# The norm's factor per token at the attention's head, applied behind the projections

## The diff under test

The inputs `hq` and `hk` are made without the factor per token: ScalarE makes `hq` block by block beside the squares, VectorE makes `hk` when the last block is added. The sums of squares (32 equal rows) are copied, turned to one value per token by TensorE after the first sample projection, and their root and reciprocal taken per token (`rms_tok`, `rstd_tok`, 128 by 3). The factor then enters the squares of the samples and units, the factor per head (one more product each), and the copies of the values. The semaphore counts of the later mixture of experts follow.

```diff
         rows_lo, rows_hi, first_turned = eps_set, wr_made, ws_turned
+        hq_made, HQ = ss0_by_dve, 1
         gate_out, up_out, down_out = (pair_of(n) for n in ["gate_out", "up_out", "down_out"])
...
                             .then_inc(hx_made, 1)
+                    if n == 1:
+                        nc.scalar.activation(hq[:, k, :], xT[:, k, :], ACT.Copy, scale=gains[:, G_B, k:k + 1])\
+                            .then_inc(hq_made, 1)
                 if n == 1:
-                    act.wait_ge(ss_out, 2)
-                    nc.scalar.activation(rms[:, :], PB[2][:, 0:T], ACT.Sqrt, bias=eps[:, 0:1], scale=1.0 / D)\
-                        .then_inc(rms_made, 1)
+                    act.wait_ge(lg_out, 2)
+                    nc.scalar.activation(rms_tok[:, 0:2], PB[7][:, 0:2 * by_token:by_token], ACT.Sqrt, bias=eps[:, 0:1],
+                                         scale=1.0 / D)
+                    nc.scalar.activation(rms_tok[0:NS, 2:3], PB[7][0:NS, 2 * by_token:2 * by_token + 1], ACT.Sqrt,
+                                         bias=eps[0:NS, 0:1], scale=1.0 / D).then_inc(rms_made, 1)
                 else:
-                    act.wait_ge(lg_out, n // 2 + 1)
+                    act.wait_ge(lg_out, n + 1)
                     nc.scalar.activation(rms_tok[:, 0:2], PB[2][:, 0:2 * by_token:by_token], ACT.Sqrt, bias=eps[:, 0:1],
...
             square_and_root(0, sqB, a_added, 0)
-            moe(0, lambda: square_and_root(1, sqB, moe_done, 0))
+
+            def open_attention():
+
+                square_and_root(1, sqB, moe_done, 0)
+                act.wait_ge(rstd_made, 2)
+            moe(0, open_attention)
 
...
                     last = nc.scalar.activation(parts[m][0:NS, h // 4, (h % 4) * HD:(h % 4 + 1) * HD], banks[h // 4][0:NS, (h % 4) * HD:(h % 4 + 1) * HD],
-                                                ACT.Square, accum_out=ss_s[0:NS, m, h:h + 1])
+                                                ACT.Square, scale=rstd_tok[0:NS, 2:3], accum_out=ss_s[0:NS, m, h:h + 1])
                 last.then_inc(samp_ss, 1)
...
                     last = nc.scalar.activation(junk_u[:, h, :], PB[u % 2][:, h * HD:(h + 1) * HD], ACT.Square,
-                                                accum_out=ss_u[:, u % 2, h:h + 1])
+                                                scale=rstd_tok[:, unit(u)[2]:unit(u)[2] + 1], accum_out=ss_u[:, u % 2, h:h + 1])
                 last.then_inc(unit_ss, 1)
...
                 act.wait_ge(unit_out, u + 1)
-                nc.scalar.activation(vrows[:, t, 512 * half:512 * (half + 1)], PB[u % 2][:, :], ACT.Copy).then_inc(vr_kept, 1)
+                nc.scalar.activation(vrows[:, t, 512 * half:512 * (half + 1)], PB[u % 2][:, :], ACT.Copy,
+                                     scale=rstd_tok[:, t:t + 1]).then_inc(vr_kept, 1)
 
...
                         act.wait_ge(sum_out, 3)
-                        nc.scalar.activation(v_s[0:NS, 512 * half:512 * (half + 1)], PB[1 + half][0:NS, :], ACT.Copy)\
+                        nc.scalar.activation(v_s[0:NS, 512 * half:512 * (half + 1)], PB[1 + half][0:NS, :], ACT.Copy,
+                                             scale=rstd_tok[0:NS, 2:3])\
                             .then_inc(vs_kept, 1)
...
                 pe.wait_ge(sq_made, KT * n + k + 1)
-                last = mm(PB[2][:, 0:T], ones, sq[:, k, :], start=(k == 0), stop=(k == KT - 1))
+                last = mm(PB[2][0:32, 0:T], ones[:, 0:32], sq[:, k, :], start=(k == 0), stop=(k == KT - 1))
                 if k == KT - 1:
                     last.then_inc(ss_out, 1)
+
+            def turn_sums():
+
+                pe.wait_ge(lgT_made, 2)
+                for t, (t0, n) in enumerate(TILES):
+                    last = tr(PB[7][0:n, t * by_token:t * by_token + 32], lgT[0:32, t0:t0 + n], ident[0:32, 0:32])
+                last.then_inc(lg_out, 1)
 
...
 
-                pe.wait_ge(lgT_made, l + 1)
+                pe.wait_ge(lgT_made, 2 * l + 1)
                 for t, (t0, n) in enumerate(TILES):
...
                         c = k % 4
-                        if half == 0:
-                            pe.wait_ge(h_made, h_base + k + 1)
+                        if half == 0 and m == 0:
+                            pe.wait_ge(hq_made, HQ + k + 1)
+                        elif half == 0:
+                            pe.wait_ge(h_made, k + 1)
                         last = mm(banks[half][32 * c:32 * c + 32, :], h[:, k, T - 32:T], slot(W_QKV[m][half], KT)[:, k, :],
...
             sample_part(0, hq, 0, (PB[4], PB[5]))
+            turn_sums()
             sample_part(1, hk, KT, (PB[2], PB[3]))
...
 
-            def normed(n, targets):
-
-                dve.wait_ge(rms_made, n + 1)
-                v.reciprocal(rstd[:, :], rms[:, :]).then_inc(rstd_made, 1)
-                dve.wait_ge(rstd_made, n + 1)
-                for dst, g in targets:
-                    for k in range(KT):
-                        v.scalar_tensor_tensor(out=dst[:, k, :], in0=xT[:, k, :], scalar=gains[:, g, k:k + 1],
-                                               in1=rstd[:, :], op0=ALU.mult, op1=ALU.mult).then_inc(h_made, 1)
             dve.wait_ge(x_kept, KT)
...
 
-            def norm_attention():
-
-                dve.wait_ge(moe_done, KT)
-                normed(1, [(hq, G_B), (hk, G_KV)])
-            moe(0, norm_attention)
+            def open_attention():
+
+                for k in range(KT):
+                    dve.wait_ge(moe_done, k + 1)
+                    v.tensor_scalar(hk[:, k, :], xT[:, k, :], gains[:, G_KV, k:k + 1], None, ALU.mult).then_inc(h_made, 1)
+                dve.wait_ge(ss_out, 2)
+                v.tensor_copy(lgT[0:32, :], PB[2][0:32, 0:T]).then_inc(lgT_made, 1)
+                dve.wait_ge(rms_made, 2)
+                v.reciprocal(rstd_tok[:, :], rms_tok[:, :]).then_inc(rstd_made, 1)
+                dve.wait_ge(rstd_made, 2)
+            moe(0, open_attention)
 
...
                 link(v.reciprocal(rs_s[0:NS, m, :], rms_s[0:NS, m, :]))
+                link(v.tensor_scalar(rs_s[0:NS, m, :], rs_s[0:NS, m, :], rstd_tok[0:NS, 2:3], None, ALU.mult))
                 for h in range(H):
...
                 link(v.reciprocal(rs_u[:, u % 2, :], rms_u[:, u % 2, :]))
+                link(v.tensor_scalar(rs_u[:, u % 2, :], rs_u[:, u % 2, :], rstd_tok[:, t:t + 1], None, ALU.mult))
                 if u >= 2:
```

## The program it belongs to

```python
def rms_norm(x, g):
    return x * lax.rsqrt(jnp.mean(x * x, axis=-1, keepdims=True) + EPS) * g

kv = rms_norm(x, kv_norm_g) @ w_kv                        # keys and values
k = partial_rope(rms_norm(kv[..., :hd].reshape(b, t, 8, 128), k_norm_g), pos)
v = kv[..., hd:].reshape(b, t, 8, 128)
q = (rms_norm(x, b_norm_g) @ w_q).reshape(b, t, 8, 128)
q = partial_rope(rms_norm(q, q_norm_g), pos)              # then block-sparse attention
```

## The kernel as it stood

| | |
|---|---|
| median of 3 runs | 1010.98 us (1007.17 to 1012.63) |
| the profiled execution: time, span | 1010.94 us, 1009.2 us |
| busy PE, DVE, ACT, POOL | 92%, 37%, 16%, 4% |
| share of the chain that ended last: PE, DMA, DVE, ACT | 72%, 13%, 9%, 2% |
| mean granted TensorE clock | 0.955 |
| HBM read | 323.10 MB, 327 GB/s over the span |

### Profiler output for the unedited kernel

One profiled execution on the slowest core, in us unless ns is written; L12 is line 12 of the kernel. 1 busy time (PEld: TensorE's weight loads), 2 busy tenths in 40 slices (PEclk: granted clock), 3 DMA queues, 4 the chain that ended last, 5 costly groups with the idle time before them and its releaser, 6 DMA issues.

```text
span 1009.2 us, 12482 instructions
## 1 busy us (share of the span) xinstructions
PE 925.3 (92%) x4255; PEld 505.0 (50%) x4255; DVE 372.9 (37%) x1799; ACT 159.9 (16%) x402; POOL 40.8 (4%) x61
## 2 busy tenths in 40 slices
PE   6999999999999989987999989775999999989997
PEld 5888888763444433433344333333674444444333
DVE  2143541022222222214597756788112221222113
ACT  2102001022000000002323220223313000000001
POOL 3000110000000000000000000000000000000000
PEclk9999999999999999999999998766899999999999
DMA  9912648029999999999679999998817989999992
GB/s 360 383 57 93 209 146 332 1 112 412 391 393 419 423 423 421 419 412 392 242 255 342 403 335 400 411 410 350 347 41 277 418 319 422 425 421 418 421 417 77
DMA packets 62783, 326.75 MB, mean 324 GB/s; under 512 B 6188, under 2 KB 6412, under 8 KB 51832
## 3 DMA queue, kind: packets, MB, share of 16 engines
q1 hardware_dynamic: 57392, 312.56, 77.3%
q0 software_dynamic: 4432, 11.10, 3.5%
q10 hardware_dynamic: 896, 2.30, 0.6%
HBM read 323.10 MB, written 6.52 MB: 327 GB/s over the span
## 4 chain that ended last, share of the span: by engine, by line
PE 72%; DMA 13%; DVE 9%; SPq 3%; issue 2%; ACT 2%; ACTq 0%; DVEq 0%; POOLq 0%
PE bank L1202 16%; PE bank L1027 12%; DMA ring<-in_moe_w_gate 10%; PE bank L1234 8%; PE bank L1347 7%; PE bank L1081 6%; PE bank L1178 4%; DVE ring L1808 4%; PE bank L1498 3%; SPq L465 3%; PE bank L1462 2%; DMA h_rows<-arena 2%; PE bank L1364 2%; PE bank L1022 1%; PE bank L1323 1%
## 5 line engine op out<-in xcount | busy, mean ns | idle before, releaser
L1202 PE MATMUL bank<-ring,arena 128*64 128x512 f32 x1024 | 230.8, 604 | 17.0 <-DMA ring<-in_moe_w_gate 14.0
L1202 PEld LDWEIGHTS bank<-ring,arena 128*64 128x64 f32 x1024 | 76.7, 139 | 161.0 <-issue 159.6
L1027 PE MATMUL bank<-arena,ring 128*128 128x264 f32 x512 | 120.4, 393 | 0.1
L1234 PE MATMUL bank<-ring,arena 128*64 128x512 f32 x512 | 113.4, 595 | 2.0 <-ACT arena L761 2.0
L1808 DVE CUSTOM_DVE_ANT_0 ring<-ring,bank 128x128 f32<-128x128 f32 x512 | 110.8, 280 | 8.4 <-PE bank L1364 7.0
L1027 PEld LDWEIGHTS bank<-arena,ring 128*128 128x128 f32 x512 | 96.8, 192 | 16.4
L1712 DVE TENSOR_TENSOR xT<-xT,bank 128x264 f32<-128x264 f32 x128 | 54.2, 428 | 123.2 <-PE bank L1178 122.1
L1347 PE MATMUL bank<-ring,arena 128*128 128x512 f32 x192 | 93.1, 635 | 1.2 <-ACT arena L880 1.2
L1234 PEld LDWEIGHTS bank<-ring,arena 128*64 128x64 f32 x512 | 36.2, 137 | 67.6 <-issue 65.2
L1178 PE MATMUL bank<-arena 128*128 128x264 f32 x256 | 67.1, 399 | 1.8 <-ACT arena L766 1.7
L1347 PEld LDWEIGHTS bank<-ring,arena 128*128 128x128 f32 x192 | 37.2, 202 | 52.5 <-issue 49.5
(11 more groups left out here) (255 smaller groups left out, 787.8 us busy)
## 6 DMA issues: line engine op xcount, KB each, us to landing
ring<-in_moe_w_gate SPq DMA_DIRECT2D x32, 2048.0 KB, 21.2
ring<-in_moe_w_up SPq DMA_DIRECT2D x28, 2048.0 KB, 18.1
ring<-in_moe_w_down SPq DMA_DIRECT2D x28, 2048.0 KB, 16.4
ring<-in_cache_k SPq DMA_DIRECT2D x64, 512.0 KB, 9.1
ring<-in_cache_v SPq DMA_DIRECT2D x64, 512.0 KB, 7.6
ring<-in_a_w_in SPq DMA_DIRECT2D x7, 2048.0 KB, 34.4
ring<-in_a_w_out SPq DMA_DIRECT2D x4, 2048.0 KB, 7.9
ring<-in_moe_w_up SPq DMA_DIRECT2D x8, 1024.0 KB, 9.6
```

The lines of the kernel that those rows point to most:

```text
L1027: return mm(bank[:, 0:T], slot(base + k // 2, 2)[:, k % 2, j * P:(j + 1) * P], hT[:, k, :], start=(k == 0), stop=(k == KT - 1))
L1202: last = mm(bank[64 * e:64 * e + 64, :], hg[:, int(odd), k, CAP * e:CAP * (e + 1)], slot(base + e, KT)[:, k, :], start=(k == 0), stop=(k = ...
L1234: last = mm(PB[4 + half][64 * e:64 * e + 64, :], heT[:, f, CAP * e:CAP * (e + 1)], slot(down[0] + e, FT)[:, f, 512 * half:512 * (half + 1) ...
```

## Measured

The kernel needs nearly the same time, 0.35% more.

The changed kernel takes 1015.06 us (median of 19 runs, 1011.24 to 1018.24) against 1011.37 us in as many runs of the kernel before: 3.69 us more, a ratio of 1.0035 with a 95% interval of 1.0023 to 1.0048. The profiled execution took 1015.25 us, with a span of 1013.5 us and a mean granted clock of 0.955, as before.

A forecast was written before the change was run, and what follows sets the result against it. The prediction took TensorE's chain as the bound, its start held by the jump past untaken code, so only additions count: 0.4 + about 1.1 us, from 1011.0 to 1012.5 us, range 1005 to 1017.

The forecast's parts named there:

- No gain at the start: First sample projection: TensorE waits for the jump at the token-count branch, not inputs, so its start stays at 476.7.
- The way to a faster end (1005.5 us): If TensorE waited for the products: start 471.1, up to 7.6 us gained less some 2; faster by over 0.5%: 0.19.
- The way to 1016 us: If ScalarE also stalls at its jump after the new wait for the sums, 1016 us; no chance of its own.
- The turn of the sums, put at 0.4 us on TensorE: Between the two sample projections, the turn adds some 0.4 us on TensorE.
- The ten products, put at 0.2 us each and 1.1 us on the path: VectorE's sample norms and units: ten small dependent products, about 0.2 us each, 2 us; about 1.1 counted.
- part of it hidden behind TensorE: Of the 2 us of added VectorE products, part was to be hidden behind TensorE and the loads.

## Afterwards

### Why the prediction was right, and where it was too small

**The main cause.** The change lost 3.7 us mainly because of the work that brings the factor in behind the projections: a factor per token in ScalarE's squares, and one more dependent product on VectorE for each sample norm and unit. Without both, the changed kernel took 1011.6 us, where the kernel before took 1010.8; the same work added to the kernel before, by a column of ones, took it from 1011.3 to 1014.8 us. Apart from the two kernels without TensorE's untaken code, the five kernels with all or half of this work took 1014.8 to 1017.4 us, and those without it 1010.8 to 1011.6. It stands in a chain that had no slack: before the change VectorE ended the first unit at 505.37 (the last step of its rotation), and TensorE came to turn that unit at 505.43. With the change the first key product comes 12.28 us after the first prompt projection instead of 11.01, and TensorE waits 1.35 us at the turn.

**No gain at the start: right, and shown.** The prediction held that TensorE's first sample projection waits for the jump past the untaken side of the branch and not for the inputs. With the change the wait was 5.63 us after 5.69, though the query inputs were ready 5.9 us ahead of the start. With TensorE's code of that side left out, the first projection came 3.10 us behind the last sum in the kernel before and without a gap in the changed one, and the two kernels fell to 1006.9 and 1006.7 us. So the wait belongs to that code and hid the 3.1 us that the shorter norm frees; where they came free, the factor work used most of them up (TensorE waits 2.7 us longer behind the first prompt projection, 36.7 us against 34.0). The Trainium skill, "Runtime: NRT & Kernel Launch", Instruction fetch mechanics, gives the loading of a far branch target as such a stall; the two runs agree, though no row shows the loading itself, and 5.6 us is what the wait took here, in a stretch with a DMA share of 1.04 before and 1.05 with the change (471 to 477 us).

**The rivals: neither came.** The way to a faster end (1005.5 us), TensorE waiting for the products, fell with that wait. The way to 1016 us, a stall of ScalarE at its own jump, didn't come: ScalarE went on 0.71 us after the reciprocal. The measured 1015.06 us lies nearer to 1016 than to the forecast of 1012.5, but for another reason; the range up to 1017 covered the missing 2.6 us by luck.

**The turn of the sums, put at 0.4 us on TensorE: about right, but the path grew by nothing.** From the first sample projection to the end of the second it was 9.39 us (478.38 to 487.77) against 9.48 (476.67 to 486.15): the turn itself took 0.34 us, but TensorE's mean granted clock up to the first prompt projection was 0.85 after 0.81 before. With the sums of squares back at 128 columns and without the factor work, where the round trip of the sums to their root and reciprocal and the inputs made without the factor are left, the kernel took 1010.9 us.

**The ten products, put at 0.2 us each and 1.1 us on the path: right each (0.23 us), too small in sum.** This is the term that was mis-sized: by the medians the factor work was worth some 3.5 us (1015.1 to 1011.6 when taken out, 1011.3 to 1014.8 when added), by TensorE's waiting in the traces 2.0 to 2.7 us, not 1.1. First, half of it was left out: the squares. Eight squares of the samples stand in front of the first sample norm, and each went from 0.25 to 0.34 us once its factor came from a column, 0.75 us in all (2.86 us for the eight with the change, 2.11 us with the factor taken out of the squares). The Trainium skill, "ScalarE: Activation LUTs", What ACT_TABLE_LOAD costs, gives about 93 ns for each column operand of an activation; the 0.09 us here agree. Second, "part of it hidden behind TensorE" asked for slack, and the slack at the first turn was 0.06 us at most. VectorE's 23.25 busy us of 24.00 in this stage before the change had pointed to it.

**A term that wasn't in the sum: the narrow sums.** Sums 32 columns wide between expert products 128 wide slowed each block from 0.89 to 1.21 us and put off the start of the projections by 1.4 us; at full width the 1.4 us were back in the trace. The medians don't resolve them: the changed kernel with wide sums took 1017.4 us, more and not less; without the factor work it took 1010.9 us with wide sums and 1011.6 with narrow ones, and the interval of the latter's ratio (0.9983 to 1.0013) leaves room for some 1.3 us. The Trainium skill, "TensorEngine Tiling (Array Packing)", Key Properties, says that a change of the tiling mode drains TensorE; the pace here is in line with it, though no row shows a drain.

**Delay or clock.** From the first prompt projection to the output projection the traced execution before the change took 228.1 us, with TensorE busy for 194.2; with the change 230.6 us, busy for 194.4, and the mean clock was 0.86 in both. So of 2.5 us more, 2.2 are waiting and not the clock. TensorE's waiting in this stretch tells the kernels apart where their times overlap: 33.9 to 34.3 us in the four traced kernels without the factor work, 36.0 to 36.7 us in the four with all of it, whatever the sums, the norm and the untaken code. Of the 4.3 us between the two traced spans (1009.2 and 1013.5), 2.5 lie here, 1.4 at the narrow sums and 0.4 elsewhere.

**What stays open.** How the medians' 3.7 us divide between the factor work and the narrow sums isn't settled, and taking out the squares' factor alone or the products alone gave nothing back in the medians (1016.9 and 1015.3 us). In both, TensorE still waited some 0.6 us at the first turn. Over the stage its waiting fell from 36.1 us with the change to 35.7 and 34.6, but in these two executions it was busy for 2.9 and 1.9 us longer with the same products. What the stage makes of a delay isn't steady: from the first key product to the output projection it took 217.1 us before, 218.3 with the change, 217.2 without the factor work, 221.5 without the squares' factor, 219.1 without the products, 221.5 with wide sums, each in one execution, the last three of them 2.0 to 3.4 us above their medians. TensorE's granted clock falls at different places in it. Eight products of a unit on TensorE's timeline with the change:

```profile
526.78 5.31 PE L1369 MATMUL bank<-ring,arena 128*128 128x512 f32 x8
```

The window on them (busy times, then the clock, 0.50):

```profile
526.80:530.00 3.20, 3.20 (x5) 1.50 (x5) 3.03 (x26) 0.00 (x0) 0.00 (x0) 0.50 0.98 311
```

The same eight products without the factor work:

```profile
525.33 3.70 PE L1369 MATMUL bank<-ring,arena 128*128 128x512 f32 x8
```

And the window on these, with the clock at 1.00:

```profile
525.30:529.00 3.70, 3.70 (x11) 1.66 (x11) 3.53 (x30) 0.00 (x0) 0.00 (x0) 1.00 0.84 277
```

One such place costs 1.6 us, as much as a term of the change; between these two executions other places made up for it. Why the clock falls at one place in one execution and at another in the next stays open.

### What to carry to other kernels

Before an operation is taken off the path, ask whether the engine behind it waits for it at all: a wait that outlasts the first finished input, here by 2.8 us, has another cause, and work freed in front of it is lost. Work moved behind a product is paid once per unit and per head there, so count each added step and each operand that turns from a constant into a column, and look for the slack of the engine that takes them, at the first place where another engine waits for it. If two additions share one chain, taking either out may bring nothing that a median shows; test them together, and the added work alone in the old kernel. Where executions spread by more than the effect, compare the busy time and the waiting of one stage.

### What the runs showed of the hardware

TensorE's wait at the jump past its untaken code lasted 5.6 to 5.7 us in every kernel that kept it, and leaving the code out was worth 3.9 us in the kernel before. An activation with its factor in a column took 0.34 us where one with a constant took 0.25 us (8 by 128). Sums 32 columns wide between products 128 wide made a block of both 0.32 us slower (1.21 instead of 0.89 us), although they fill fewer columns. And a kernel's single executions differ by several microseconds (1009.13 to 1020.75 us with wide sums, where the shortest had a mean granted clock of 0.959 and the longest of 0.949), so one profile tells where a delay sits, and only the medians tell what it is worth.
